# Token sums of the FFN's input: formed by VectorE, tile by tile

## The edit

GpSimd no longer forms the token sums; VectorE does. The first two thirds come at the end of the steps s = 5 and s = 6 of its loop, behind the splits of tiles 3 and 4. The last third comes behind the split of tile 8 and ahead of `behind()`. The waits for the split and for the previous sum stay; GpSimd clears its pads behind its last tile, as before.

```diff
@@ ln_affine on GpSimd @@
                     gp.tensor_tensor(y, y, gb[:, 1, :], ALU.add).then_inc(x1_rdy, 1)
-                    if tile == NT - 2:
-                        l = i1 // 2
-                        clear_pads(f_a[l], out_done, NT * (l + 1))
-                    if tile >= NT - 4:
-                        token_sums(i1 // 2, tile - (NT - 4))
-
-            def token_sums(l, s):
-
-                t3, t2, t4, t1 = (t_source(x)[:, s, :] for x in range(4))
-                rows, n = NT * (2 * l + 1), 4 * (3 * l + s)
-                gp.wait_ge(act_rdy, rows + s + 1)
-                gp.wait_ge(mod_done, rows + s + 4)
-                gp.tensor_tensor(t1, t3, t1, ALU.subtract).then_inc(t_sum, 1)
-                gp.wait_ge(t_sum, n + 1)
-                gp.wait_ge(act_rdy, rows + s + 4)
-                gp.tensor_tensor(t3, t2, t3, ALU.subtract).then_inc(t_sum, 1)
-                gp.wait_ge(t_sum, n + 2)
-                gp.tensor_tensor(t2, t2, t1, ALU.subtract).then_inc(t_sum, 1)
-                gp.wait_ge(t_sum, n + 3)
-                gp.tensor_tensor(t4, t4, t2, ALU.subtract).then_inc(t_sum, 1)
+                clear_pads(f_a[i1 // 2], out_done, NT * (i1 // 2 + 1))
@@ ln_vec on VectorE @@
+                def token_sums(s):
+
+                    t3, t2, t4, t1 = (t_source(x)[:, s, :] for x in range(4))
+                    v.wait_ge(act_rdy, NT * i4 + s + 4)
+                    n = 4 * (3 * l + s)
+                    for x, (o, a, b) in enumerate(((t1, t3, t1), (t3, t2, t3), (t2, t2, t1), (t4, t4, t2))):
+                        if x:
+                            v.wait_ge(t_sum, n + x)
+                        v.tensor_tensor(o, a, b, ALU.subtract).then_inc(t_sum, 1)
+
                     if 2 <= s < NT - 2:
                         split(s - 2)
+                    if s >= NT - 4 and s < NT - 2:
+                        token_sums(s - (NT - 4))
                 mean1(NT - 1)
...
                 split(NT - 2)
                 split(NT - 1)
+                token_sums(2)
                 behind()
```

## What the kernel has to compute

```python
for l in range(DEPTH):
    ...
    x = layer_norm(alpha * x + g1 * (m @ w_out[l]), ln_g[l, 0], ln_b[l, 0])
    u = layer_norm(x) * (1 + sc2) + sh2
    f = conv_ffn(u, w_up[l], ffn_conv_w[l], ffn_conv_b[l], w_down[l])
    x = layer_norm(alpha * x + g2 * f, ln_g[l, 1], ln_b[l, 1])
```

## Where the time went without the edit

| | us |
|---|---|
| median of 3 runs | 2702.6 (2700.54 to 2703.94) |
| the profiled execution's own time | 2703.37 |
| its span in the profile | 2701.6 |
| TensorE (PE) busy | 2572.6 (95%) |
| VectorE (DVE) busy | 1615.1 (60%) |
| ScalarE (ACT) busy | 1071.3 (40%) |
| GpSimd (POOL) busy | 454.1 (17%) |

### Its profile

One profiled execution on the slowest core, in us unless ns is written; L12 is line 12 of the kernel. 1 busy time (PEld: TensorE's weight loads), 2 busy tenths in 40 slices (PEclk: granted clock), 3 DMA queues, 4 the chain that ended last, 5 costly groups with the idle time before them and its releaser, 6 DMA issues. The chain is left out here.

```text
span 2701.6 us, 35763 instructions
## 1 busy us (share of the span) xinstructions
PE 2572.6 (95%) x13380; PEld 2288.6 (85%) x13380; DVE 1615.1 (60%) x2410; ACT 1071.3 (40%) x1700; POOL 454.1 (17%) x265
## 2 busy tenths in 40 slices
PE   5799799999899999999999899999899999999997
PEld 2488588778899999987777899988899999997886
DVE  2326677758766666645675433357866666654665
ACT  4412577746333332334645411126533323323442
POOL 1060477726000000000222000016000000000220
PEclk7799899999999999999999899999999999999999
DMA  9920100023222222155774212122322222245563
GB/s 325 314 91 9 60 1 1 14 81 109 65 67 70 67 71 73 57 207 200 242 257 146 95 47 70 53 88 78 96 73 73 73 70 67 66 166 174 195 211 134
DMA packets 209221, 294.43 MB, mean 109 GB/s; under 512 B 11513, under 2 KB 146661, under 8 KB 209119
## 3 DMA queue, kind: packets, MB, share of 16 engines
q1 hardware_dynamic: 205892, 284.62, 32.2%
q0 software_dynamic: 2736, 8.01, 0.8%
q10 hardware_dynamic: 491, 0.42, 0.1%
HBM read 247.73 MB, written 45.29 MB: 108 GB/s over the span
## 5 line engine op out<-in xcount | busy, mean ns | idle before, releaser
L2903 PE MATMUL ps<-d_ring,hs 128*128 128x512 f32 x2376 | 557.9, 395 | 1.9 <-PE ps L2903 1.3
L2903 PEld LDWEIGHTS ps<-d_ring,hs 128*128 128x128 f32 x2376 | 445.8, 188 | 113.9 <-issue 9.3
L1718 DVE TENSOR_TENSOR d_ring<-d_raw,d_ring 128x1024 fp32r<-128x1024 f32 x132 | 181.3, 1373 | 226.1 <-ACT hs L1043 225.8
L1027 POOL TENSOR_TENSOR ey<-ey,gb_end 128x1024 f32<-128x1024 f32 x15 | 39.1, 2607 | 1462.6 <-ACT ey L1542 1462.6
L2768 PE MATMUL ps<-act_b,w_A 128*128 128x384 f32 x1584 | 282.3, 336 | 2.7 <-DVE act_b L1718 2.7
L2768 PE MATMUL ps<-act_a,w_A 128*128 128x384 f32 x1584 | 282.2, 336 | 2.7 <-DVE act_a L1718 2.7
L2768 PEld LDWEIGHTS ps<-act_b,w_A 128*128 128x128 f32 x1584 | 275.1, 188 | 3.5 <-DVE act_b L1718 1.7
L2768 PEld LDWEIGHTS ps<-act_a,w_A 128*128 128x128 f32 x1584 | 275.1, 188 | 3.4 <-DVE act_a L1718 1.7
L1043 ACT ACTIVATE d_ring<-d_raw 128x1024 fp32r<-128x1024 f32 x132 | 139.8, 1059 | 285.3 <-PE ps L2903 248.6
L2556 PE MATMUL ps<-act_b,uw 128*128 128x384 f32 x1440 | 251.7, 337 | 0.3 <-PE ps L2903 0.3
L2556 PEld LDWEIGHTS ps<-act_b,uw 128*128 128x128 f32 x1440 | 250.3, 189 | 1.6 <-issue 1.6
(11 more groups left out here) (281 smaller groups left out, 4202.3 us busy)
## 6 DMA issues: line engine op xcount, KB each, us to landing
d_raw<-in_w_down SPq DMA_DIRECT2D x132, 512.0 KB, 3.4
ada_w<-in_w_ada SPq DMA_DIRECT2D x52, 512.0 KB, 7.1
h_rows<-fh SPq DMA_DIRECT2D x44, 576.0 KB, 3.6
h_raw<-h_rows SPq DMA_DIRECT2D x132, 192.0 KB, 3.7
raw_u<-in_w_up SPq DMA_DIRECT2D x44, 512.0 KB, 5.4
raw_odd<-in_w_up SPq DMA_DIRECT2D x40, 512.0 KB, 5.0
end_w<-in_w_ada SPq DMA_DIRECT2D x24, 512.0 KB, 7.3
late_w<-in_w_ada SPq DMA_DIRECT2D x20, 512.0 KB, 6.7
```

The source lines that it names most:

```text
L1027: chain(gp.tensor_tensor(y, y, gb_end[l][:, 0, :], ALU.mult))
L1718: return v.tensor_tensor(dst, src, hi.bitcast(F32), ALU.subtract)
L2903: mm = pe.matmul(out, h[:, a, tile % 3 * P:(tile % 3 + 1) * P], d[:, w, 512 * half:512 * half + 512], start=f == 0 and (a, w) == (0, 0), s ...
```

## Measured

Run time went up by 0.68%.

The changed kernel takes 2720.93 us (median of 4 runs, 2717.59 to 2723.85) against 2701.72 us (4 runs of before beside it): a ratio of 1.0068, 95% interval 1.0053 to 1.0083, or 19.2 us more by the medians. Its profiled execution took 2721.85 us.

What follows compares the result with a forecast made beforehand. TensorE, running with short waits for tiles, was to be held up by VectorE's program order: 9.7 us in each of two norms, some 19 us, nothing given back afterwards, giving 2721 us (2712 to 2728).

Steps and rivals of the forecast that it cites:

- both terms of the sum: In each middle layer norm: first two thirds delay the last split near 6.8 us; last third adds 2.9 us.

## Afterwards

### Why the prediction was right

The forecast was 2721 us (2712 to 2728), slower; 2720.93 us was measured. The main cause of the loss: VectorE runs in program order, and the subtractions for the first two thirds stand ahead of the next tile's moments, where they take 4.9 us a group instead of 2.9, so that TensorE gets the tiles late. With these two groups alone on VectorE the kernel lost 14.5 of 19.2 us; with the last third alone, 1.9 us by the medians and 3.8 by the ratio of 1.0014.

Point by point, in the second norm where nothing else is said, times relative to the transpose of tile 4 in either kernel:

- The first group would wait for GpSimd's add and bring the next moments 5.2 us late. Right: 4.95 us (5.72 against 0.77 us).
- TensorE would lose about 2.9 us at the next transpose. Right: 2.7 us (14.56 against 11.86 us).
- The tile after it would come about 9 us late. Right: 8.5 us (20.34 against 11.87 us).
- Some 2 us would come back where GpSimd's own sums no longer stand ahead of its affine, so that the last split would be 6.8 us late. Right: at the end of the split of tile 5 the delay was down to 6.5 us (35.44 against 28.90 us). The last split ended 6.5 us late in the first norm (47.67 against 41.15 us) and 7.5 us in the second (48.69 against 41.17), where TensorE itself had become late by its lower clock, as told below.
- The last third would add 2.9 us ahead of the FFN's preparation, 9.7 us in each norm. Right. TensorE's first products with the prepared weights came 9.2 us late in the first norm (69.92 against 60.75 us) and 10.2 us in the second (70.98 against 60.76), so some 2.7 us came on top of the delay at the last split. In the kernel with the last third alone, the delay was 1.8 us: there the last split ended 0.9 us earlier than before, as the second half of the last tile's affine no longer met GpSimd's group.
- The products after the norms would give nothing back. Not quite: the stretch between the two norms was 1.9 us shorter in the changed kernel (1155.1 against 1157.0 us). In four other kernels with parts of the change it lay between 1155.7 and 1157.2 us, so it is not settled how much of that is the change's. Behind the second norm nothing came back: 758.5 us in both.

The steps are best measured up to TensorE's 12 products that wait for VectorE (`<-DVE fv`), shortly ahead of the FFN's first run of 60 up products. From the transpose of tile 4 to there the kernel before takes 71.80 us in the first norm and 71.82 in the second. With the first two thirds alone on VectorE it is 79.21 and 79.20 us, 7.4 more in each norm; with the last third alone 73.60 and 73.66, 1.8 more. The changed kernel takes 80.97 and 82.03: 9.2 us more in the first norm, the sum of the two parts, and 10.2 in the second, together 19.4. These are lines of the second norm, before and then changed: eight transposes and the 24 products behind them (before alone), the split of tile 5, the products that need it (changed alone), the last split and the 12 products.

```profile
1889.40 1.03 PE L2481 MATMUL ps<-con,ln_z 128*128 128x128 f32 x8
...
1890.19 4.40 PE L2768 MATMUL ps<-act_a,w_S 128*128 128x384 f32 x24
...
1894.74 1.21 DVE L1718 TENSOR_TENSOR act_a<-ln_u,act_a 128x1024 fp32r<-128x1024 f32 x1
...
1905.86 2.36 DVE L1718 TENSOR_TENSOR act_a<-lnv,act_a 128x1024 fp32r<-128x1024 f32 x2 [0.18 <-DVEq L1830]
...
1938.87 2.32 PE L2768 MATMUL ps<-act_a,w_S 128*128 128x384 f32 x12 [3.26 <-DVE fv L2085]
```

```profile
1907.12 1.22 DVE L1699 TENSOR_TENSOR act_a<-ln_u,act_a 128x1024 fp32r<-128x1024 f32 x1
...
1909.96 4.33 PE L2762 MATMUL ps<-act_a,w_A 128*128 128x384 f32 x24
...
1919.23 2.36 DVE L1699 TENSOR_TENSOR act_a<-lnv,act_a 128x1024 fp32r<-128x1024 f32 x2 [0.44 <-ACT act_a L1024]
...
1954.93 4.18 PE L2762 MATMUL ps<-act_a,w_S 128*128 128x384 f32 x12 [4.42 <-DVE fv L2079]
```

So the mechanism and both terms of the sum were right. That the median met 2721 us to a tenth is luck: the four runs lie 6.3 us apart, and the profiled execution lost 21.7 us between the transpose of tile 4 and the 60 products of its two norms, and was 3.6 us shorter elsewhere.

One term was missing: TensorE's clock. In these two stretches, from the transpose of tile 4 to the 60 products, TensorE was busy for 146.1 us instead of 135.3 with the same products, at a granted clock of 0.90 in both against 0.96 and 0.98. Part of these 10.8 us took the place of waits for late tiles: the 48 products ahead of the transpose of tile 5 took 12.73 us in the second norm of the changed kernel and 11.18 in its first, and the waits behind them were 0.97 and 2.56 us. No run separates the rest. In the second norm of the changed kernel TensorE waited 3.89 us for a late tile, and the products behind it ran partly at the lower of its two levels, 1.2 GHz. The windows of the changed kernel and, below it, of the same part of the kernel before (from, to, length, busy TensorE time, granted clock, DMA):

```profile
core 0: us, PE busy (x), PEclk, DMA share, GB/s
...
1902.00:1910.00 8.00, 7.92 (x33) 0.62 0.32 131
```

```profile
core 0: us, PE busy (x), PEclk, DMA share, GB/s
...
1889.00:1897.00 8.00, 6.59 (x42) 1.00 0.32 131
```

At a granted clock of 0.62 the 24 products took 6.42 us instead of 4.40, 2.0 us, of which about 1.6 us passed on: the next products began at 1909.96, though the split that they need ended at 1908.34. The first norm had a shorter wait there, 2.25 us, and its 24 products took 5.16 us. Behind the 12 products that wait for VectorE the clock counts again: from their start to the 60 products it was 7.00 and 6.25 us in the changed kernel. In the kernel before it was 6.68 and 4.23, so these 2.3 us of the 21.7 may be chance as well as the change.

That VectorE's added work alone explains the loss was the strongest rival, as 24 subtractions of 0.72 us are 17.2 us. Two runs speak against it. With the first two groups cut to 8 columns, at the same places, the kernel still lost 8.2 us, and the first subtraction of a group was recorded with 2.26 us where the others took 0.17. With all subtractions at full size but those two groups moved to where VectorE waits for ScalarE's root, it lost 10.1 us: the place alone is worth some 9 us. What remains there is in the trace: the last split of the second norm ended 1.2 us later than before (42.33 against 41.17 us), and the last third added 2.7 us, so that the 12 products came 3.9 us late; in the first norm they came 3.8 us late.

That the two engines exclude each other on such operands is shown by the pairs in the trace: the add took 3.24 us beside the split and 2.38 us alone, and the group of four 4.93 us beside the add and 2.86 us alone. The Trainium skill states the same in "SBUF — State Buffer", section "Who interferes with whom": a VectorE instruction with two SBUF inputs contends with a GpSimd instruction that reads SBUF, and the one that comes second blocks until the first ends. The trace agrees, with the 8-column subtraction that lasted 2.26 us.

### What to carry to other kernels

A move of work from one engine to a faster one is priced by what stands behind it in the program order of the new engine, not by its duration: here 0.7 us subtractions that took GpSimd 1.3 us lost 19.2 us, since on GpSimd they held the tiles' chain up by 1.5 us a group and on VectorE each of the first two groups stood in it with 4.9 us. Before placing a two-operand VectorE instruction, look at what GpSimd does at that moment: begun while its add still ran, a group took 4.9 us; begun while it was idle, 2.8 us. A busy time that grows by as much as the span is no proof of cause; moving the same work shows it.

### What was not expected of the hardware

A wait for the other engine is recorded as duration of the instruction that waits: the 8-column subtraction shows as 2.26 us of busy VectorE, and nothing in the idle columns tells of it. Part of VectorE's 17.8 us of added busy time is therefore waiting: four groups with about 2.07 us each are 8.3 us. The kernel before had such waits too, and some of them are gone (the second half of the last tile's affine took 2.13 us and now takes 1.28), so that the sum comes out near the work alone.

A late tile was followed by a second loss on TensorE: after its wait of 3.89 us the granted clock of the next 8 us was 0.62, and the eight transposes took 1.97 us instead of 1.03. The wait just ahead does not tell by itself whether this happens: behind a wait of 2.05 us the 48 products took 12.73 us in the second norm of the changed kernel, and 11.18 us behind an equal wait in its first. The kernel before falls to 0.79 in 1923 to 1931 us, around its own wait of 2.57 us.
